# Moving the remainders of the V rows from VectorE to GpSimd in a decoder layer with expert retrieval

## The edit

GpSimd's loop over the groups of the V phase now runs over all 32 groups. In each it issues the fetches of that group as before (groups 1 to 30), and then makes the four remainders of the V rows, in order. VectorE keeps the remainders of `w` and no longer makes those of V.

```diff
@@ GpSimd
-            for g in range(1, LAST):
-                fetched(2 * ((g - 1) % 2), 2, SECOND + 2 * (g - 1), 4)
+
+            def remainder(g, s):
+                pool.wait_ge(v_used, START + 4 * g + (s - 3))
+                pool.wait_ge(vh_up, START + 4 * g + (s + 1))
+                pool.tensor_tensor(vl[s][:, :], vraw[s][:, :], vh[s][:, :].bitcast(F32), ALU.subtract)\
+                    .then_inc(vl_up, 1)
+            for g in range(GROUPS):
+                if 0 < g < LAST:
+                    fetched(2 * ((g - 1) % 2), 2, SECOND + 2 * (g - 1), 4)
+                for s in range(4):
+                    remainder(g, s)
@@ VectorE
             def remainders(g, s):
                 dve.wait_ge(v_used, START + 4 * g + (s - 3))
-                dve.wait_ge(vh_up, START + 4 * g + (s + 1))
-                dve.tensor_tensor(vl[s][:, :], vraw[s][:, :], vh[s][:, :].bitcast(F32), ALU.subtract)\
-                    .then_inc(vl_up, 1)
                 dve.wait_ge(wh_up, START + 4 * g + (s + 1))
                 dve.tensor_tensor(wl[s][:, :], w[s % 2][:, :], wh[s][:, :].bitcast(F32), ALU.subtract)\
                     .then_inc(wl_up, 1)
```

## The computation

```python
def chunk(args):
    xc, ic, gc = args
    u = jnp.take(U, ic, axis=0)
    act = jax.nn.gelu(jnp.einsum('chkd,cd->chk', u, xc), approximate=False)
    vv = jnp.take(V, ic, axis=0)
    return jnp.einsum('chk,chkd->cd', gc * act, vv)
...
x = _layer_norm(alpha * x + gt2 * y, ln2_g[l], ln2_b[l])
```

## The kernel as it stood

| | value |
|---|---|
| median of three runs | 2122.65 us |
| the profiled execution's own time | 2123.55 us |
| its span in the profile | 2121.8 us |
| TensorE busy, share of the span | 90% |
| VectorE / ScalarE / GpSimd busy | 67% / 35% / 27% |
| 1660 to 1740 us: TensorE, VectorE, ScalarE, GpSimd busy | 80.00, 66.03, 29.54, 24.25 us |
| 1660 to 1740 us: granted clock, DMA share, GB/s | 1.00, 0.98, 354 |
| V remainder on VectorE (128x1024) | 1224 ns |
| rounding of V on ScalarE (128x1024) | 1061 ns |
| one dot on VectorE | 1220 ns |

### Its profile

How to read it: one execution, slowest core, us unless ns; L and a number is a source line. 1 busy time by engine, 2 the same in 40 slices (tenths; PEclk the granted TensorE clock), 3 DMA queues, 4 the chain that set the end, 5 groups by cost and what they waited for, 6 DMA issues and landing times.

```text
span 2121.8 us, 33140 instructions
## 1 busy us (share of the span) xinstructions
PE 1911.8 (90%) x10322; PEld 1599.3 (75%) x10322; DVE 1424.2 (67%) x2902; ACT 733.0 (35%) x1304; POOL 569.5 (27%) x435
## 2 busy tenths in 40 slices
PE   2889896786877999999999999996999999999995
PEld 2343585675733787879999999996998888888884
DVE  4187535435334577775688888884768888888886
ACT  1221224333312343435444444341243333333331
POOL 3011422031101232314422322323424333333311
PEclk9999998998988999999999999998999999999998
DMA  7373100000050333334699988889979999999981
GB/s 265 103 247 100 40 1 1 0 0 0 0 210 30 116 112 110 120 100 155 226 305 301 304 300 300 288 277 342 342 273 413 354 357 357 349 350 361 354 284 53
DMA packets 244203, 434.82 MB, mean 205 GB/s; under 512 B 84578, under 2 KB 157636, under 8 KB 244164
## 3 DMA queue, kind: packets, MB, share of 16 engines
q1 hardware_dynamic: 207300, 300.12, 40.9%
q0 software_dynamic: 36864, 134.23, 17.6%
HBM read 379.77 MB, written 54.53 MB: 205 GB/s over the span
## 4 chain that ended last, share of the span: by engine, by line
PE 64%; DMA 1%; DVE 1%; issue 1%; ACT 0%; POOL 0%; SPq 0%; POOLq 0%; ACTq 0%; DVEq 0%
PE bank L1318 25%; PE bank L1709 8%; PE bank L1710 8%; PE bank L1711 8%; PE bank L1298 5%; PE bank L1646 5%; PE bank L1692 4%; DMA urows<-in_peer_u 1%; PE bank L1658 1%; DMA gates<-SS 0%; POOL wide L1626 0%; DVE n_stats L1118 0%; DVE wide L2012 0%; DVE wide L2010 0%; DVE wide L1128 0%
## 5 line engine op out<-in xcount | busy, mean ns | idle before, releaser
L1318 PE MATMUL bank<-hh,uh 128*128 128x384 f32 x1024 | 358.3, 350 | 0.0
L1318 PE MATMUL bank<-hl,uh 128*128 128x384 f32 x1024 | 344.6, 337 | 0.0
L1709 PE MATMUL bank<-vh,wh 128*128 128x512 f32 x768 | 299.1, 389 | 3.1 <-DVE wl L1971 3.1
L1711 PE MATMUL bank<-vh,wl 128*128 128x512 f32 x768 | 299.0, 389 | 0.0
L1710 PE MATMUL bank<-vl,wh 128*128 128x512 f32 x768 | 299.0, 389 | 0.0
L1376 POOL DMA_INDIRECT vsel<-in_peer_v,picks x128 | 153.6, 1200 | 425.5 <-DVE gt L1402 411.5
L1805 ACT ACTIVATE vh<-vraw 128x1024 fp32r<-128x1024 f32 x128 | 135.9, 1061 | 287.7 <-PE bank L1711 272.6
L1376 POOL DMA_INDIRECT usel<-in_peer_u,picks x108 | 146.7, 1359 | 247.5 <-DVE usel L1383 233.9
L1968 DVE TENSOR_TENSOR vl<-vraw,vh 128x1024 fp32r<-128x1024 f32 x128 | 156.7, 1224 | 81.7 <-ACT vh L1805 81.7
L1318 PE MATMUL bank<-hh,ul 128*128 128x384 f32 x1024 | 198.4, 335 | 0.0
L1318 PEld LDWEIGHTS bank<-hl,uh 128*128 128x128 f32 x1024 | 194.4, 190 | 0.0
(11 more groups left out here) (314 smaller groups left out, 3106.2 us busy)
## 6 DMA issues: line engine op xcount, KB each, us to landing
urows<-in_peer_u SPq DMA_DIRECT2D x128, 512.0 KB, 7.8
vraw<-in_peer_v SPq DMA_DIRECT2D x128, 512.0 KB, 6.1
ada<-in_ada_w SPq DMA_DIRECT2D x12, 2048.0 KB, 8.7
scored<-act_out SPq DMA_DIRECT2D x128, 192.0 KB, 4.2
gates<-SS SPq DMA_DIRECT2D x16, 1536.0 KB, 13.0
gtile<-gates SPq DMA_DIRECT2D x32, 768.0 KB, 7.3
act_in<-scored SPq DMA_DIRECT2D x128, 192.0 KB, 6.2
wt<-in_w_in SPq DMA_DIRECT2D x19, 512.0 KB, 3.9
```

Of the source, the lines that this page charges most:

```text
L1318: last = pe.matmul(bank, u[:, k, :], h[:, k, :], start=(n == 0), stop=(n == 3 * KD - 1))
L1709: pe.matmul(b, wh[s][:, cols], vh[s][:, half], start=first, stop=False)
L1711: last = pe.matmul(b, wl[s][:, cols], vh[s][:, half], start=False, stop=stop)
```

## A guess before measuring

TensorE was taken to bound the kernel at 16.32 us a group; a 17.2 us fetch loop loses 26 us over 29 groups, less 5 of lead, some 21, less a little: 2140 us, between 2121 and 2162.

## Measured

Run time went up by 6.0%.

| | before | after |
|---|---|---|
| median | 2123.09 us (2121.01 to 2124.01) | 2248.99 us (2247.91 to 2250.41) |
| ratio, 95% interval | 1 | 1.0595 [1.0577, 1.0613] |
| span in the profile | 2121.8 us | 2248.7 us |
| VectorE busy, whole span | 1424.2 us (67%) | 1559.6 us (69%) |
| GpSimd busy, whole span | 569.5 us (27%) | 863.3 us (38%) |

The kernel is 126 us slower. VectorE was given less to do, and its busy time rose by 135 us.

The account below looks back on a forecast made before the run.

Parts of the forecast that it names:

- TensorE bounds the phase before the change: V phase, 1500 to 2060 us: TensorE busy throughout, its 768 first-product matmuls together waiting 3.1 us; one group takes 16.32 us.
- taking 4.9 us of subtractions from VectorE gives nothing by itself: V phase, VectorE: four remainders a group, 4 x 1.22 = 4.9 us, lie off the path that sets the end.
- four subtractions cost GpSimd 9.8 us and with the fetches 16.0 us a group: V phase, GpSimd: 4 x 2.45 = 9.8 us plus 6.2 us for four fetches, 16.0 without waits, just fits in 16.32.
- close a loop through landing, dots, w, its rounding, the V rounding and two remainders: V phase, one group: from first fetch until the next may start, about 17.2 us, 0.9 more than TensorE needs.
- 5 us of lead in all: V phase: the lead of VectorE and GpSimd over TensorE first absorbs about 5 of 26 us, leaving some 21 lost.
- the little that I took off for fetches that land sooner: V phase fetches: in a less crowded queue transfers land nearer the 6.0 us minimum, so a little less than 21 us lost.
- the two dots on VectorE end at about 10.2: V phase, VectorE: second U fetch lands 8.9 us after the group's first fetch, and both dots end at about 10.2.

## Looking back

### Why the prediction was wrong

The prediction was 2140 us, between 2121 and 2162; the kernel took 2249. The direction was right, the size was not, and the main cause was not in it.

**The main cause.** GpSimd's subtraction and any VectorE operation with two SBUF inputs do not run at the same time. With the four V remainders of a group (four steps) on GpSimd, `wl`, VectorE's remainder of `w`, of 128x384, went from 0.55 us to 2.14 in the mean and to 5.4 beside two subtractions in a row. With zeros written by GpSimd in place of the V remainders, nothing read and nothing subtracted, the kernel took 2177 us in place of 2249 (2174 with writes as long as a subtraction), and `wl` 0.56 us. With real subtractions, the fetches issued a group earlier and `w` moved to PSUM, `wl` was free of the hold and VectorE's dots took it over: 6.4 us in place of 1.2. This is the rule that the Trainium skill gives on its page "SBUF — State Buffer", section "Who interferes with whom": a VectorE instruction with two SBUF inputs contends with a GpSimd instruction that reads SBUF, not with one that only writes it. The trace agrees, in both halves: 5.4 us beside subtractions, 0.56 beside writes; and 0.56 with one input in PSUM. No run here has GpSimd compute without reading SBUF, so that it is the reading that counts on GpSimd's side is not shown by the runs alone.

**How it makes 20.3 us a group.** All of VectorE's work in this phase has two SBUF inputs: `w` 4 x 0.55, `wl` 4 x 0.55, the dots of the fetched U rows 2 x 1.22, the weighted sums of the fetched V rows 2 x 1.28 and their weights (`wsel`) 0.15, which is 9.6 us. To that come the times it is held, 4.8 us (one `wl`), 1.8 (another) and 2.2 (`wsel`), 8.8 us, and four waits of 0.59 us for ScalarE's rounding of `w`, 2.4 us. These waits are new: in the kernel before, the V remainder stood between `w` and `wl`, and `wl` never waited. That makes 20.8, less about 0.5 us, as an operation often begins 0.08 us before the end of the one ahead of it: the 20.3 us that the trace shows. VectorE has no other idle time, so its work and its holds fill the group. TensorE needs 16.3.

**Step by step.**

- That TensorE bounds the phase before the change, and that taking 4.9 us of subtractions from VectorE gives nothing by itself: right. It had no idle time to give back.
- That four subtractions cost GpSimd 9.8 us and with the fetches 16.0 us a group, and so just fit: nearly right (9.8 and 5.4). With writes of 2.2 us in their place (8.9 us a group) and the fetches issued a group earlier the kernel took 2124.85 us, as before the change, so a GpSimd that is nearly full costs nothing by itself. The last 1 us a group, up to the subtractions' length, was not run with early fetches.
- That the fetches, now behind the remainders, close a loop through landing, dots, w, its rounding, the V rounding and two remainders: the mechanism was right, its size was not. I had the loop at 17.2 us, 0.9 above TensorE's 16.3, less 5 us of lead in all; with writes in place of the subtractions it ran at 18.3 us in the mean (18.1 with the longer writes). The fetches landed later: the two dots ended 11.4 us after the group's first fetch (10.8 with the longer writes) and not 10.2. That was worth 52 us, not 21. So the little that I took off for fetches that land sooner had the wrong sign.
- The step that failed outright is "the two dots on VectorE end at about 10.2": it let VectorE work while GpSimd subtracts. In the changed kernel the dots began only when both subtractions had ended, and finished 12.8 us after the group's first fetch. That is 2.6 of the 3.1 us by which the group, 20.3 us, exceeds my 17.2. I used both engines' durations as they had been alone.
- The two causes hide each other. Writes in place of the subtractions alone won 72 us, and earlier fetches alone 8 us (2241 us); both together won all of it (2124.85 us). While VectorE is held during the first two subtractions the fetches land in time anyway: its dots never waited for one. With the writes they waited 140 us in 400.

**It could have been read beforehand.** In the routing phase of the kernel before, a VectorE operation with two SBUF inputs met a subtraction of GpSimd. VectorE's timeline and then GpSimd's:

```profile
981.95 3.42 DVE L1877 TENSOR_TENSOR st<-ff,iota 128x1024 f32<-128x1024 f32 x1
985.40 1.23 DVE L1408 TENSOR_TENSOR SS<-SS,sif 128x1024 f32<-128x1024 f32 x1
986.55 1.22 DVE L1410 TENSOR_TENSOR st<-st,sif 128x1024 f32<-128x1024 f32 x1
987.89 1.22 DVE L1413 TENSOR_REDUCE IS<-SS 128x1024 f32 x1
```

```profile
981.63 2.66 POOL L1341 TENSOR_TENSOR ul<-uraw,uh 128x1024 fp32r<-128x1024 f32 x1 [2.68 <-ACT uraw L1333]
986.64 3.38 POOL L1341 TENSOR_TENSOR ul<-uraw,uh 128x1024 fp32r<-128x1024 f32 x1 [2.36 <-ACT uraw L1333]
```

The first operation took 3.42 us where its like took 1.22, and five microseconds later it was GpSimd's turn to take 3.38 in place of 2.4. The reduction beside that same subtraction, with one input, kept its 1.22 us. A mean of 2449 ns over 41 had hidden this: 39 of the 41 took 2.34 to 2.53 us, as they met no operation with two SBUF inputs, or only the last 0.3 us of one.

### What to carry to other kernels

Before moving elementwise work with two SBUF inputs from VectorE to GpSimd, add the two engines' times for such work in one period, and do not take the larger: here 9.8 + 9.6 us stood against a period of 16.3, and it became 20.3. The sum is only the least it can be. With `w` in PSUM it was 9.8 + 7.4 = 17.2 us, and the group still took 19.85. GpSimd may have room on the page (27% busy) and still have none beside VectorE. And an engine that works in order carries its fetches behind whatever is put before them: issue them a period early when it is given compute. Here that gave back 52 us once the hold was gone, and 8 us while it was there.

### What the runs showed of the hardware

- VectorE got in between two subtractions of GpSimd in one place of the group and not in the other: the pair that held one `wl` for 5.38 us took 4.71 us, the pair that held a `wl` and a `wsel` for 2.36 and 2.35 us took 5.08. What decides this is open. It isn't the order of the starts in the profile: that `wl` starts at 1790.23 us, and the subtraction that holds it at 1790.47.
- The hold does not grow with the size of the held operation: `wsel`, of two elements, took 2.35 us in place of 0.15.
- TensorE's granted clock was 0.91 to 0.96 in the steady stretches of the changed kernel, where it waited between groups, and 1.00 in those with the writes. This set nothing: groups near 1800 us (clock 0.91) took 20.3 us and groups near 2030 us (clock 0.96) 20.3 us too.
